# Paired inner rows in the feed-forward stages of a two-block transformer

## What was changed

In the eight stages of width 2816 two neighbouring chunks now share one flipped tile of 128x1024, one send to HBM, one set of four fetches, one activation for the high part and one subtraction for the low part; the eleventh chunk goes alone. There is one flipped tile, where there were three of 128x512. The down-projection waits for a pair. The scripts of ScalarE and VectorE are written anew, with separate ones for `ffn1` and `ffn2` past the first stage; TensorE's are as they were. The second stack's `ff2` keeps single chunks. The scripts of the last `ffn2` are left out below; there too, `x1` comes behind a `W` and the order is that of the middle script, with `norm` steps at its ends.

```diff
--- before.py
+++ after.py
@@ -950,19 +950,16 @@
 
 class Flips:
 
-    def __init__(self, m, r, name, chunks, kts, held, turns):
+    def __init__(self, m, r, name, chunks, kts, held, turns, pair=1):
         n = kts * S
-        self.kts, self.n, self.chunks, self.held, self.turns = kts, n, chunks, held, turns
+        self.kts, self.n, self.chunks, self.held, self.turns, self.pair = kts, n, chunks, held, turns, pair
+        self.batches = [range(c, min(c + pair, chunks)) for c in range(0, chunks, pair)]
         self.high = r(name + "h", [P, chunks, n], F32R)
         low = r.top
-        self.low = r(name + "l", [P, chunks + 1, n], F32R)
-        self.raw = m.tensor(name + "r", [P, chunks + 1, n], F32, low)
+        self.low = r(name + "l", [P, chunks + pair, n], F32R)
+        self.raw = m.tensor(name + "r", [P, chunks + pair, n], F32, low)
         self.rows = [r(f"{name}b{i}", [P, n]) for i in range(held)]
-        self.flipped = [r(f"{name}f{i}", [P, n]) for i in range(turns)]
+        self.flipped = [r(f"{name}f{i}", [P, pair * n]) for i in range(turns)]
 
     def block(self, x):
         return lambda kk, t: x[:, kk // self.kts, (t * self.kts + kk % self.kts) * P:(t * self.kts + kk % self.kts + 1) * P]
@@ -975,12 +972,23 @@
 
         return self.rows[c % self.held].rearrange("p (q b j) -> p b q j", b=4, j=32)
 
-    def back(self, c):
-
-        return self.raw[:, c + 1, :].rearrange("p (a q j) -> p q a j", a=4, j=32)
-
-    def turned(self, x, c):
-        return x[:, c, :].rearrange("p (q a j) -> p q a j", a=4, j=32)
+    def part(self, c):
+
+        j, i, q = c // self.pair, c % self.pair, self.n // P
+        whole = self.flipped[j % self.turns][:, 0:len(self.batches[j]) * self.n]
+        return whole.rearrange("p (b q j) -> p b q j", b=4, j=32)[:, :, i * q:(i + 1) * q, :]
+
+    def fetched(self, j, rows=slice(None)):
+        c, m = self.batches[j][0] + self.pair, len(self.batches[j])
+        return self.raw[rows, c:c + m, :].rearrange("p c x -> p (c x)")
+
+    def back(self, j):
+
+        return self.fetched(j).rearrange("p (a q j) -> p q a j", a=4, j=32)
+
+    def turned(self, x, j):
+        c, m = self.batches[j][0], len(self.batches[j])
+        return x[:, c:c + m, :].rearrange("p c (q a j) -> p (c q) a j", a=4, j=32)
 
 
 def vector_flip(k, f, g):
@@ -988,51 +996,67 @@
     for c in range(f.chunks):
         for t in range(2):
             k.wait_ge("hidden", g, c, t)
-        if c >= f.turns:
-            k.wait_ge("sent", g, c - f.turns)
-        k.e.transpose(f.flipped[c % f.turns].rearrange("p (b q j) -> p b q j", b=4, j=32), f.blocks(c)).then_inc(*k.up("dve_flip", ("flip", g, c)))
+        if c // f.pair >= f.turns:
+            k.wait_ge("sent", g, c // f.pair - f.turns)
+        k.e.transpose(f.part(c), f.blocks(c)).then_inc(*k.up("dve_flip", ("flip", g, c)))
+        yield
+
+
+def pool_send(k, f, g):
+
+    for j, batch in enumerate(f.batches):
+        n = len(batch) * f.n
+        k.wait_ge("flip", g, batch[-1])
+        if j >= 4:
+            k.wait_ge("fetched", g, j - 4)
+        k.e.dma_start(k.t["turned"][j % 4, :, 0:n], f.flipped[j % f.turns][:, 0:n]).then_inc(*k.up(f"dma_send{j % 3}", ("sent", g, j), by=16))
+        yield
+
+
+def pool_fetch(k, f, g):
+
+    for j, batch in enumerate(f.batches):
+        n = len(batch) * f.n // 4
+        k.wait_ge("sent", g, j)
+        for b in range(4):
+            rows = k.t["turned"][j % 4, :, n * b:n * b + n].rearrange("(a i) r -> i a r", a=4)
+            k.e.dma_start(f.fetched(j, slice(32 * b, 32 * b + 32)).rearrange("i (a r) -> i a r", a=4), rows).then_inc(
+                *k.up(f"dma_fetch{j % 3}", *([("fetched", g, j)] if b == 3 else []), by=16))
         yield
 
 
 def pool_hidden(k, plan, si, nxt, script):
 
     f, g = (ffn_room if si.name != "ff2" else ff2_room)(k.m)["f"], si.g
-    n = f.n // 4
-    for c in range(f.chunks):
-        k.wait_ge("flip", g, c)
-        if c >= 4:
-            k.wait_ge("fetched", g, c - 4)
-        k.e.dma_start(k.t["turned"][c % 4, :, 0:f.n], f.flipped[c % f.turns][:, :]).then_inc(*k.up(f"dma_send{c % 3}", ("sent", g, c), by=16))
-        k.wait_ge("sent", g, c)
-        for b in range(4):
-            rows = k.t["turned"][c % 4, :, n * b:n * b + n].rearrange("(a i) r -> i a r", a=4)
-            k.e.dma_start(f.raw[32 * b:32 * b + 32, c + 1, :].rearrange("i (a r) -> i a r", a=4), rows).then_inc(
-                *k.up(f"dma_fetch{c % 3}", *([("fetched", g, c)] if b == 3 else []), by=16))
+    send, fetch = pool_send(k, f, g), pool_fetch(k, f, g)
+    for _ in f.batches:
+        next(send)
+        next(fetch)
 
 
 def scalar_flipped(k, f, g):
 
-    for c in range(f.chunks):
-        k.wait_ge("fetched", g, c)
-        k.e.activation(f.turned(f.high, c), f.back(c), ACT.Copy).then_inc(*k.up("act_turned_hi", ("hT", g, c, "hi")))
+    for j in range(len(f.batches)):
+        k.wait_ge("fetched", g, j)
+        k.e.activation(f.turned(f.high, j), f.back(j), ACT.Copy).then_inc(*k.up("act_turned_hi", ("hT", g, j, "hi")))
         yield
 
 
 def vector_flipped(k, f, g):
 
-    for c in range(f.chunks):
-        k.wait_ge("fetched", g, c)
-        k.wait_ge("hT", g, c, "hi")
-        if c:
-            k.wait_ge("hT", g, c - 1, "lo")
-        k.e.tensor_tensor(f.turned(f.low, c), f.back(c), f.turned(f.high, c).bitcast(F32), ALU.subtract).then_inc(
-            *k.up("dve_turned_lo", ("hT", g, c, "lo")))
+    for j in range(len(f.batches)):
+        k.wait_ge("fetched", g, j)
+        k.wait_ge("hT", g, j, "hi")
+        if j:
+            k.wait_ge("hT", g, j - 1, "lo")
+        k.e.tensor_tensor(f.turned(f.low, j), f.back(j), f.turned(f.high, j).bitcast(F32), ALU.subtract).then_inc(
+            *k.up("dve_turned_lo", ("hT", g, j, "lo")))
         yield
 
 
 def ffn_room(m):
     r = Room(m)
-    return dict(f=Flips(m, r, "hh", 11, 2, 2, 3), sg=[r(f"sg{i}", [P, 256]) for i in range(4)])
+    return dict(f=Flips(m, r, "hh", 11, 2, 2, 1, 2), sg=[r(f"sg{i}", [P, 256]) for i in range(4)])
 
 
 FFN_FIRST_PE = """
@@ -1040,51 +1064,61 @@
 W W W W W next W W W W
 """
 FFN_FIRST_ACT = """
-W W x1 squares W W squares squares gate W W W gate W W W gate W turn W gate W W W W W W turn W gate W W turn W W W
-gate W W turn W gate W W W W W W W gate gate W W W W W gate turn W W W W W turn turn W W gate W W W turn W W W turn
-turn W turn W W W W W W W W W W W next W W W
+W W W squares squares W W squares W W gate gate W W W W gate W W W W turn gate W W W W gate W W turn W W gate W W W
+W gate W W turn W W gate W W W W gate W W turn W W gate W W W W gate W W turn W W W W turn W W W W W W W W W W W W
+W W W next W W x1 W
 """
 FFN_FIRST_DVE = """
-W W W squares squares W squares x1 gate flip W gate W W W W W flip W gate turn flip gate W flip W W W W W turn W W
-turn W gate W W flip W W W gate W flip turn W gate W W W W W gate W flip W W W W flip gate W turn flip gate W W W W
-turn W W flip turn W gate W flip W W turn turn W W turn W turn out W W W W W W W W W W W W W next W out out W W
+W W W squares squares squares W W W W gate gate flip W W flip W W gate flip W W W W turn gate flip W W W W gate
+flip W W turn W W gate flip W W W W gate flip W W turn W W gate flip W W W W gate flip W W turn W W gate flip W W W
+W gate flip W W turn W W W W turn W W W W W W out W W W W W W W W W next W W out out x1 W
 """
 FFN_PE = """
 W x1 W W W W W W W W W W W W W W W W W W W W W W W W W W W W W W W W W W W W W W W W W W W W W W W W W W W W W W W W W
 W W W W W W W next W W
 """
-FFN_ACT = """
-x1 W W W W W W W gate W W W gate W W gate W turn turn W W gate W W W W turn W gate W W turn W W W gate W W W W gate
-turn W W turn gate W W W W turn W gate W W W turn W gate W W W W turn gate W W W turn W W W W turn W W W W W W W W W W
-W W W W next W W
+FFN_NEXT_ACT = """
+W x1 W W gate W W W W gate W W W W gate W W turn W W gate W W W W gate W W turn W W gate W W W W gate W W turn W W
+gate W W W W gate W W turn W W gate W W W W gate W W turn W W W W turn W W W W W W W W W W W W W W W W W next W
 """
-FFN_DVE = """
-x1 W W W W W gate W W flip W gate W W flip W W turn gate flip W W turn W gate W flip W W W turn W W gate flip W W W
-turn W gate W flip W W W turn gate W flip W W turn W gate W flip turn W gate W W flip W W turn W gate W flip W W turn
-gate W flip W W turn W W W W turn W W W out W W W W W W W W W W next out out W W W W
+FFN_MID_ACT = """
+W x1 W W W W gate W W gate W W W W gate W W turn W W gate W W W W gate W W turn W W gate W W W W gate W W turn W W
+gate W W W W gate W W turn W W gate W W W W gate W W turn W W W W turn W W W W W W W W W W W W W W W W W next W
+"""
+FFN_NEXT_DVE = """
+W x1 W W gate flip W W W W gate flip W W W W gate flip W W turn W W gate flip W W W W gate flip W W turn W W gate
+flip W W W W gate flip W W turn W W gate flip W W W W gate flip W W turn W W gate flip W W W W gate flip W W turn W
+W W W turn W W W W W W out W W W W W W W W W W W next out out W
+"""
+FFN_MID_DVE = """
```

(25 more changed lines are left out.)

## The program it belongs to

```python
def swiglu(h, w_gu, w_down):
    gate, up = jnp.split(h @ w_gu, 2, axis=-1)
    return (jax.nn.silu(gate) * up) @ w_down

for i in range(DEPTH):          # DEPTH = 4
    x = x + 0.5 * swiglu(rmsnorm(x, ffn1_norm[i]), ffn1_w_gu[i], ffn1_w_down[i])
    h = rmsnorm(x, mix_norm[i])
    m = gated_deltanet(...) or stick_breaking_attention(...) or dsa_sparse_attention(...)
    x = x + m
    x = x + 0.5 * swiglu(rmsnorm(x, ffn2_norm[i]), ffn2_w_gu[i], ffn2_w_down[i])
return rmsnorm(x, final_norm)
```

## The kernel as it stood

| what | value |
|---|---|
| median of 3 runs | 2894.26 us (2892.33 to 2895.02) |
| span of the profiled execution | 2891.6 us (no other time of that execution is at hand) |
| TensorE busy | 2851.9 us, 99% |
| VectorE busy | 1795.2 us, 62% |
| ScalarE busy | 1578.0 us, 55% |
| GpSimd busy | 452.6 us, 16% |
| chain that ended last | PE 87%, DVE 6%, ACT 4%, issue 1%, DMA 1% |

### Its profile

The page is one execution under the profiler, slowest core; times in us unless marked ns, Lnnn a source line. Parts: engine busy times, 40 slices in busy tenths (PEclk is TensorE's granted clock), DMA queues, the critical chain, the costliest instruction groups (busy, mean ns, idle before and its releaser), DMA issues.

```text
span 2891.6 us, 35970 instructions
## 1 busy us (share of the span) xinstructions
PE 2851.9 (99%) x14255; PEld 2419.0 (84%) x14255; DVE 1795.2 (62%) x2190; ACT 1578.0 (55%) x1982; POOL 452.6 (16%) x700
## 2 busy tenths in 40 slices
PE   9999999999999999999999999999999999999998
PEld 7888888888988888878888898888888888888887
DVE  5558666565666556466556487566675665775664
ACT  5448854544554454565444388643566463566462
POOL 1203512021002112041202107121000020000020
PEclk9999999999999999999999999999999999999999
DMA  8764267576548677537767653476645686645684
GB/s 277 234 191 129 88 218 239 195 247 214 173 155 245 214 227 238 181 117 225 227 207 241 200 159 117 133 247 212 200 147 174 214 278 220 194 146 176 217 278 158
DMA packets 397047, 574.90 MB, mean 199 GB/s; under 512 B 20016, under 2 KB 248624, under 8 KB 396880
## 3 DMA queue, kind: packets, MB, share of 16 engines
q1 hardware_dynamic: 372624, 508.62, 54.7%
q0 software_dynamic: 23680, 62.95, 7.0%
q10 hardware_dynamic: 576, 1.05, 0.1%
HBM read 540.03 MB, written 32.51 MB: 198 GB/s over the span
## 4 chain that ended last, share of the span: by engine, by line
PE 87%; DVE 6%; ACT 4%; issue 1%; DMA 1%; SPq 0%; POOL 0%; DVEq 0%; ACTq 0%
PE ps L430 26%; PE ps L432 26%; PE ps L431 26%; PE ps L616 2%; DVE lo L656 2%; DVE qkv L1609 2%; PE ps L503 1%; PE ps L505 1%; PE ps L504 1%; ACT goz L1400 1%; PE ps L587 1%; ACT hi L638 1%; PE ps L603 1%; ACT sl L1400 1%; ACT qkv L1400 0%
## 5 line engine op out<-in xcount | busy, mean ns | idle before, releaser
L656 DVE TENSOR_TENSOR lo<-raw,hi 128x2048 fp32r<-128x2048 f32 (+3 forms) x473 | 1052.6, 2238 | 451.0 <-ACT hi L638 451.0
L638 ACT ACTIVATE hi<-raw 128x2048 fp32r<-128x2048 f32 (+2 forms) x487 | 907.4, 1871 | 766.6 <-DMA raw<-in_ffn_w_gu 283.7
L430 PE MATMUL ps<-hi,xh 128*128 128x512 f32 (+1 forms) x2208 | 865.8, 392 | 3.3 <-DVE xl L812 2.4
L432 PE MATMUL ps<-hi,xl 128*128 128x512 f32 (+1 forms) x2208 | 858.4, 389 | 0.0
L431 PE MATMUL ps<-lo,xh 128*128 128x512 f32 (+1 forms) x2208 | 857.8, 388 | 0.0
L430 PEld LDWEIGHTS ps<-hi,xh 128*128 128x128 f32 x2208 | 415.0, 188 | 88.2 <-DVE lo L656 4.1
L432 PEld LDWEIGHTS ps<-hi,xl 128*128 128x128 f32 x2208 | 414.7, 188 | 85.8
L431 PEld LDWEIGHTS ps<-lo,xh 128*128 128x128 f32 x2208 | 415.1, 188 | 84.0 <-issue 1.0
L430 PE MATMUL ps<-hi,hhh 128*128 128x512 f32 x704 | 274.6, 390 | 0.0
L432 PE MATMUL ps<-hi,hhl 128*128 128x512 f32 x704 | 274.0, 389 | 0.0
L431 PE MATMUL ps<-lo,hhh 128*128 128x512 f32 x704 | 273.9, 389 | 0.0
(11 more groups left out here) (440 smaller groups left out, 3403.3 us busy)
## 6 DMA issues: line engine op xcount, KB each, us to landing
raw<-in_ffn_w_gu SPq DMA_DIRECT2D x348, 512.0 KB, 4.8
raw<-in_ffn_w_down SPq DMA_DIRECT2D x80, 1024.0 KB, 5.0
raw<-in_w_ff SPq DMA_DIRECT2D x64, 1024.0 KB, 5.4
raw<-in_w_in SPq DMA_DIRECT2D x60, 1024.0 KB, 5.1
raw<-in_gdn_w_in SPq DMA_DIRECT2D x32, 1024.0 KB, 5.5
turned<-hhf POOLq DMA_DIRECT2D x88, 256.0 KB, 4.5
hhr<-turned POOLq DMA_DIRECT2D x352, 64.0 KB, 4.0
raw<-in_sb_w_in SPq DMA_DIRECT2D x12, 1024.0 KB, 5.1
```

The costliest lines, as they stand in the source:

```text
L430: e.matmul(o, a1, r1, start=kk == 0, stop=False)
L432: i = e.matmul(o, a2, r1, start=False, stop=kk == kts - 1)
L638: k.e.activation(k.m.hi[q % RING][:, 0:n], k.m.raw[q % RING][:, 0:n], ACT.Copy).then_inc(*k.up("act_piece_hi", ("hi", q)))
L656: k.e.tensor_tensor(m.lo[i][:, 0:n], m.raw[i][:, 0:n], m.hi[i][:, 0:n].bitcast(F32), ALU.subtract).then_inc(*k.up("dve_piece_lo", ("split" ...
```

## Measured

New time over old: 1.0028, so close to no change.

The changed kernel took 2901.14 us (median of 7 runs, 2900.52 to 2901.65); the kernel before took 2892.35 us (7 runs, 2891.36 to 2895.02; three of them are those of the table above, with 2894.26 us). The ratio is 1.0028, 95% interval 1.0017 to 1.0039: slower by 8.8 us, or 0.3%. The profiled execution took 2900.52 us and has a span of 2898.7 us, 7.1 us more than the span before.

The account below looks back on a forecast made before the run. The prediction took TensorE to bound the kernel wherever the change acts. Pairing counted zero and the seams 7 x 0.4 = 2.8 us, so 2894.3 + 2.8 = 2897 us, likely within 2890 to 2905.

Parts of the forecast that it names:

- TensorE bounds the middle of the stages and pairing gains zero: Middle of feed-forward stages: TensorE busy 173.90 us of 173.90; joining inner rows' work saves only on waiting engines, zero gain.
- the single flipped tile makes no stall: Inner rows: the one flipped buffer must be sent before the next pair's first flip; chunks every 10.9 us, no stall expected.
- the order at the seams is what can reach the end: Seams between stages: `x1` now follows one weight step instead of leading; counted as 2.8 us slower over seven seams.
- The outcome held likeliest, no change (0.60): Whole kernel: chances given were same 0.60, slower 0.28, faster 0.12.
- 0.4 us at each of seven seams, 2.8 us: Seams: a quarter of the stall counted, 0.4 us at each of seven, 2.8 us together.
- strongest way to be slower: Seams: split in front at both ends, none hidden, stalls TensorE 2 us at each of seven, 14 us, giving 2908 us.
- a stall of 1.6 us: At a seam, one more 2.29 us split ahead of `xl` puts its first block near 560.9, stalling TensorE about 1.6 us.
- The place of the stall: At a seam: `x1` behind one weight step makes `xl` late for TensorE's fifth input block, a stall of about 1.6 us.
- a place of possible gain: Mixers' entries: only they could make it faster by over 0.2%, 5.8 us, through splits done earlier; faster had chance 0.12.

## Afterwards

### Why the prediction had the right cause and too small a loss

The main cause of the loss of 8.8 us: at the seams between stages the new scripts put a split of weights ahead of the preparation of the next stage's input (`xl`, its low part, comes last), and TensorE runs dry there: its matmuls fall behind by 8.46 us at seven places of the trace. It is not the pairing: the paired kernel with the old order at the seams took 2894.4 us beside 2893.2 us of the kernel before (ratio 1.0004, 0.9995 to 1.0013), and the kernel before with only the new order at the seams took 2903.1 us.

- **That TensorE bounds the middle of the stages and pairing gains zero: right.** Its busy time still fills each window (172.00 us of 172.00). The doubled instructions are cheaper than two single ones, by 2 x 687 - 1218 = 156 ns on VectorE and 2 x 612 - 1062 = 162 ns on ScalarE (median durations over the whole trace), five times a stage, on engines that wait anyway. The Trainium skill, "Perfetto Trace Analysis", section "Optimizing Scalar/DVE Operations", gives a per-instruction overhead on SBUF of about 60 ns for VectorE and 93 ns for ScalarE as busy time, about twice that as profiled, and says that grouping helps "if the engine is saturated". The trace agrees with the condition: VectorE is busy 62% of the span, ScalarE 55%, and with the old order at the seams the time did not move. The 156 and 162 ns are differences of profiled durations; twice that page's figures gives an estimate of about 120 and 186 ns, so here VectorE's overhead is larger than the estimate and ScalarE's smaller, and the measured ones count.
- **That the single flipped tile makes no stall: right.** VectorE waited 1.8 us in all for the tile to be sent, and TensorE never for an inner row.
- **That the order at the seams is what can reach the end: right.** The direction and the range, 2890 to 2905 us, held. The point, 2897 us, was 4.1 us short, and that it was no further off is luck: it stood on 2894.3 us for the kernel before, whose median over seven runs is 2892.4. The loss itself was put at 2.8 us and measured 8.8, 6.0 us more. The new script of the first stage, of which the prediction did not speak, also gave back 1.2 us, luck of the same kind. The outcome held likeliest, no change (0.60), is right only as far as 0.3% counts as none.
- **The step that failed was the size: 0.4 us at each of seven seams, 2.8 us.** It measured 8.46 us, 1.2 us a seam. The prediction's strongest way to be slower, 2 us at each seam with a split in front at both ends, 14 us in all, is a little nearer to what happened. The failed step took a stall of 1.6 us and cut it to a quarter, because VectorE was idle for 8.18 us ahead of the earlier `xl` and could take splits there. It took one, and that did harm: the extra split moved ahead of `next` needs a piece of weights that had only just landed, at 549.7 us. ScalarE had been waiting 3.87 us for that transfer and VectorE 3.49 us for ScalarE, and both then did the split with the input of the next stage behind it. Idle time ahead of an instruction is only room for work whose inputs are there and that the script puts there: with `next` put back alone VectorE idled for 7.86 us ahead of the earlier `xl`, and all three splits still came behind it. From the start of the split to the start of `xl` it took 553.95 - 549.72 = 4.23 us, and TensorE had work for 554.57 - 1.52 - 549.72 = 3.33 us.
- **The place of the stall was named wrongly in part.** The prediction saw it at `x1`, which makes the second half of the input. In the changed kernel the three seams between feed-forward stages stall at `next`, which makes the first half, four input blocks earlier, and the delay there hides that of `x1`. With `next` put back alone, `x1` stalls TensorE by 1.54, 1.51 and 1.51 us at exactly those seams, close to the 1.6 us that the prediction worked out, and the kernel took 2900.5 us; with `x1` put back alone it took 2899.9 us. Each fault covers the other: one fault alone costs 7.3 or 6.7 us against 2893.2 us of the kernel before, both together 8.8 us against 2892.4 us, measured at another time.
- **Two of the seven seams were others.** `x1` moved in seven feed-forward stages, three behind another one and four behind a mixer. Of the four entries from a mixer only the two from gated mixers stall (1.06 and 1.04 us). Two entries of mixers behind `ffn1` stall too (1.37 and 0.45 us), and the prediction had counted those as a place of possible gain.

The Trainium skill, "PSUM — Partial Sum Buffer", section "Engine vs sequencer instructions", says that the queues of ScalarE and VectorE are strictly first in, first out. The trace agrees: at one seam TensorE wrote the turned input from 549.25 us on, in 1.04 us, and ScalarE's `xh`, the high part, still stood behind a split until 551.54 us.

### What to carry to other kernels

On an engine that works strictly in its program's order, the place of a step can count more than its cost: look at the seams, where the bottleneck's next input is made, and keep work that waits for a transfer behind it, even if the engine seems idle there. When a diff makes instructions cheaper and writes their order anew, price the two apart, and try the cheaper work in the old order. When two misplaced steps lie on one path, putting back either alone can show almost nothing, so put back both before a cause is dropped.

### What the runs showed of the hardware that was not expected

A short wait costs TensorE more than the profile gives as its length. The seven waits sum to 6.72 us and the lag that they left to 8.46 us, about 0.25 us more for each. At the wait of 1.52 us the starts show where it lies: a matmul is listed with 0.39 us, but without a wait the next one starts 0.23 us behind it, so 0.16 us of overlap is lost ahead of the wait (counted from an end that is modelled); and the second matmul behind the wait starts 0.31 us after the first, 0.08 us later than usual.

The granted clock fell at one seam in some runs and not in others, and the length of the waits does not settle it. At the entry of the second stack TensorE of the kernel before waited 2.44 us, and in the 3.5 us behind it the granted clock was 0.59 of full speed on average: most of that stretch ran at the lower level, 1.2 GHz, with matmuls started 0.43 us apart instead of 0.227. In the kernel after two shorter waits, 1.44 and 2.02 us, stand there instead, with useful work between them, and the clock stays at 1.00; the sum at that seam is the same within 0.01 us. But with `x1` alone put back nearly the same two waits, 1.44 and 2.00 us, were followed by a granted clock of 0.51 from 2042.5 to 2046.0 us, and TensorE lost 1.59 us more at that seam. What decides between the two is not shown. Windows of the kernel before, then of the kernel after, behind the waits (the clock is the third figure from the end):

```profile
2031.00:2034.50 3.50, 3.50 (x10) 2.79 (x11) 1.80 (x5) 2.30 (x3) 0.00 (x0) 0.59 0.52 144
```

```profile
2043.00:2046.00 3.00, 2.72 (x12) 2.27 (x13) 1.04 (x4) 0.00 (x0) 0.00 (x0) 1.00 0.00 0
```
